# Residual spilled in pairs of rows, operand sums on VectorE and accumulators moved, in a two-layer decoder step

## What was changed

The residual is spilled in transfers of two rows and one block each for rows 0 to 9, issued as the output projection goes on, and in one transfer per block for the six last rows. The accumulators of the plain units move from the space of `h` to the slots 10 to 13 of the activations, and ScalarE's wait for the spill goes. The six operand sums of each layer (`T` 1 to 3 for two halves) and the second half of `T3` move from GpSimd to VectorE: one sum ahead of the taps of six steps of the plain units, `T3` behind them. GpSimd's order is then only weight loads there.

```diff
-        acc_v = lambda i, a, n: Hf(ACC_O + (2 * i + a) * (WB - 12), n)
-        acc2 = lambda i: Hf(ACC_O + 2 * i * (WB - 12), 2 * (WB - 12)).rearrange("p (a w) -> p a w", a=2)
+        plain_acc = lambda l: CT[l][:, 10:14, :].rearrange("p k w -> p (k w)").bitcast(F32)
+        acc_v = lambda l, i, a, n: plain_acc(l)[:, (2 * i + a) * (WB - 12):(2 * i + a) * (WB - 12) + n]
...
                 def P7(j):
                     E[j] = pair_of_banks((l, "E", j), next_pair())
                     p.wait_ge(*v_wsum.at(l, j, 3))
-                    p.wait_ge(*v_quad.at(l, "T3"))
-                    p.wait_ge(*g_sum.at(l, "T3"))
+                    p.wait_ge(*v_quad.at(l, "T3", 1))
...
                 def P6(j):
-                    p.wait_ge(*g_sum.at(l, "T", 2, 1))
+                    p.wait_ge(*v_quad.at(l, "T", 2, 1))
...
                 def P4(j):
-                    p.wait_ge(*g_sum.at(l, "T", 3, 1))
+                    p.wait_ge(*v_quad.at(l, "T", 3, 1))
...
             # ScalarE, taps
                     a.wait_ge(*filled.at(*key))
-                    a.wait_ge(*s_st[0].at(l))
...
             # VectorE
+            def row_sum(l, i, p):
+                v.wait_ge(*v_row.at(l, "n", KC - 1, p + 1))
+                v.wait_ge(*filled.at(l, "ss", "n", 2))
+                if i:
+                    v.wait_ge(*v_quad.at(l, "T", i, p))
+                x, y = ((x_quad(l, 0, p, 1), x_quad(l, 0, p, 0)), (x_quad(l, 8, p, 1), xsum(l, 0, p)), (x_quad(l, 8, p, 0), xsum(l, 1, p)))[i]
+                e.tensor_tensor(out=xsum(l, i, p), in0=x, in1=y, op=ALU.subtract).then_inc(*v_quad.up(l, "T", i + 1, p))
+
             def ffn(l):
                 behind, left = None, list(range(0, KC, 4))
+                sums_left = [(i, p) for p in range(2) for i in range(3)]
                 ffn_hist(l, 0)
                 for js, b in plain_steps():
...
                     for j in js:
...
+                        if not left and sums_left and (j, b) != (0, 1):
+                            row_sum(l, *sums_left.pop(0))
                         behind = taps(l, j, b, behind)
+                while sums_left:
+                    row_sum(l, *sums_left.pop(0))
                 v.wait_ge(*filled.at(l, "up", PLAIN - 1, 1, 2))
-                e.tensor_tensor(out=x_quad(l, 0, 0, 1), in0=x_quad(l, 8, 0, 1), in1=x_quad(l, 0, 0, 1), op=ALU.subtract).then_inc(*v_quad.up(l, "T3"))
+                for c in range(2):
+                    e.tensor_tensor(out=x_quad(l, 0, c, 1), in0=x_quad(l, 8, c, 1), in1=x_quad(l, 0, c, 1), op=ALU.subtract).then_inc(*v_quad.up(l, "T3", c))
...
             # GpSimd
             def ffn(l):
-                row_sums(l, 0)
-                row_sums(l, 1)
-                loads(4)
-                g.wait_ge(*filled.at(l, "up", PLAIN - 1, 1, 2))
-                e.tensor_tensor(out=x_quad(l, 0, 1, 1), in0=x_quad(l, 8, 1, 1), in1=x_quad(l, 0, 1, 1), op=ALU.subtract).then_inc(*g_sum.up(l, "T3"))
-                loads(2 * (PLAIN - 2))
+                loads(2 * PLAIN)
                 loads(2 * (FC - PLAIN) + (len(FGS) - 1) * HALF)
...
             # SyncE
-            def spill(l, b):
+            def spill(l, b, k, nk):
                 lo, hi = fb(l, b)
-                s.wait_ge(*v_res.at(l, "out", KC - 1, b))
-                e.dma_start(out=h_dram[:, :, lo:hi], in_=hv(h_t, 0, KC, lo, hi)).then_inc(*s_st[b].up(l, by=16))
+                s.wait_ge(*v_res.at(l, "out", k + nk - 1, b))
+                e.dma_start(out=h_dram[:, k:k + nk, lo:hi], in_=hv(h_t, k, nk, lo, hi)).then_inc(*s_st[b].up(*((l,) if k + nk == KC else (l, k)), by=16))
...
                 ffn_state(l, 0)
+                for k in range(0, KC - WTAIL, 2):
+                    for b in range(3):
+                        spill(l, b, k, 2)
                 for b in range(3):
-                    spill(l, b)
+                    spill(l, b, KC - WTAIL, WTAIL)
                 ffn_state(l, 1)
```

More of the change, by code:

```diff
@@ L362, in build_program @@
         Hb = lambda o, n: h_t[:, o:o + n // 2].bitcast(BF16)
-        acc_v = lambda i, a, n: Hf(ACC_O + (2 * i + a) * (WB - 12), n)
-        acc2 = lambda i: Hf(ACC_O + 2 * i * (WB - 12), 2 * (WB - 12)).rearrange("p (a w) -> p a w", a=2)
+        plain_acc = lambda l: CT[l][:, 10:14, :].rearrange("p k w -> p (k w)").bitcast(F32)
+        acc_v = lambda l, i, a, n: plain_acc(l)[:, (2 * i + a) * (WB - 12):(2 * i + a) * (WB - 12) + n]
+        acc2 = lambda l, i: plain_acc(l)[:, 2 * i * (WB - 12):2 * (i + 1) * (WB - 12)].rearrange("p (a w) -> p a w", a=2)
         wq = lambda l: WQMAX - 8 * l
@@ L1028, in taps @@
                     a.wait_ge(*filled.at(*key))
-                    a.wait_ge(*s_st[0].at(l))
                     if acc_free[i3] is not None:
                         a.wait_ge(*v_act.at(*acc_free[i3]))
-                    e.activation(out=acc_v(i3, i, n), in_=bank_of(key)[:, 2:2 + n], func=AF.Identity, scale=cs("ffw", (l * FC + j) * 6 + 3 * i + 2)).then_inc(*a_tap.up(l, j, i, b))
+                    e.activation(out=acc_v(l, i3, i, n), in_=bank_of(key)[:, 2:2 + n], func=AF.Identity, scale=cs("ffw", (l * FC + j) * 6 + 3 * i + 2)).then_inc(*a_tap.up(l, j, i, b))
                     if i == 0 and behind:
@@ L1042, in silu @@
                 a.wait_ge(*(v_tap.at(l, j, "sample") if b == 2 else v_tap.at(l, j, 0, b)))
-                e.activation(out=acc_v(i3, 0, hi - lo), in_=acc_v(i3, 0, hi - lo), func=AF.Silu).then_inc(*a_gate.up(l, "ffn", j, b))
+                e.activation(out=acc_v(l, i3, 0, hi - lo), in_=acc_v(l, i3, 0, hi - lo), func=AF.Silu).then_inc(*a_gate.up(l, "ffn", j, b))
             def copied_quad(l, name, j, out, bank):
@@ L1427, in taps @@
                             v.wait_ge(*v_tap.at(l, j, i, b, 1))
-                        ins = e.scalar_tensor_tensor(out=acc_v(i3, i, npr), in0=out[:, k:k + npr], scalar=cs("ffw", o + 3 * i + k), in1=acc_v(i3, i, npr), op0=ALU.mult, op1=ALU.add)
+                        ins = e.scalar_tensor_tensor(out=acc_v(l, i3, i, npr), in0=out[:, k:k + npr], scalar=cs("ffw", o + 3 * i + k), in1=acc_v(l, i3, i, npr), op0=ALU.mult, op1=ALU.add)
                         ins.then_inc(*v_tap.up(*((l, j, i, b, 1) if k else (l, j, i, b))))
@@ L1437, in taps @@
                 if b == 2:
-                    av = acc2(i3)
+                    av = acc2(l, i3)
                     v.wait_ge(*v_hist.at(l, "ffn", 0))
@@ L1446, in act @@
                 v.wait_ge(*(v_tap.at(l, j, "sample") if b == 2 else v_tap.at(l, j, 1, b)))
-                e.tensor_tensor(out=CT[l][:, j % 16, lo:hi], in0=acc_v(i3, 0, hi - lo), in1=acc_v(i3, 1, hi - lo), op=ALU.mult).then_inc(*v_act.up(l, j, b))
+                e.tensor_tensor(out=CT[l][:, j % 16, lo:hi], in0=acc_v(l, i3, 0, hi - lo), in1=acc_v(l, i3, 1, hi - lo), op=ALU.mult).then_inc(*v_act.up(l, j, b))
             def weight_sums(l, j, only=(1, 3, 2, 4)):
@@ L1730, in pool_weights @@
                 e.dma_start(out=wpl_v, in_=w_pool[l * 512:(l + 1) * 512, :].rearrange("(g c) d -> c g d", c=128)).then_inc(*s_wpl.up(l, by=16))
[L1732 to L1739, removed]
             def embedding(l):
```

## The computation

```python
# h: residual, D_MODEL = 2048, D_FF = 5632
h = h + concat([y_a, y_b, y_c]) @ w_out            # output projection
hn = rmsnorm(h, norm_ffn)
up = hn @ w_up                                     # (B, S, 2*D_FF)
upc, new_ffn = causal_dwconv(st_ffn, up, ffn_conv) # width 3
h = h + (silu(upc[..., :D_FF]) * upc[..., D_FF:]) @ w_down
```

## Where the time went without the edit

| what | value |
|---|---|
| time, median of 3 runs | 2991.01 us (2989.47 to 3313.22) |
| profiled execution, time | 2987.98 us |
| its span on the slowest core | 2986.4 us |
| PE busy | 2877.9 us (96%) |
| DVE busy | 1917.6 us (64%) |
| ACT busy | 963.2 us (32%) |
| POOL busy | 579.9 us (19%) |
| PE lines in the chain that ended last | L477 45%, L709 35%, L672 6% |
| DMA `wb<-w_up` in that chain | 2% |
| POOL `U` L1739 in that chain | 1% |

### Profiler output for the unedited kernel

How to read it: one execution, slowest core, us unless ns; L and a number is a source line. 1 busy time by engine, 2 the same in 40 slices (tenths; PEclk the granted TensorE clock), 3 DMA queues, 4 the chain that set the end, 5 groups by cost and what they waited for, 6 DMA issues and landing times.

```text
span 2986.4 us, 58893 instructions; the slowest of 8 cores (2977.9 to 2986.4 us)
## 1 busy us (share of the span) xinstructions
PE 2877.9 (96%) x22059; PEld 2069.6 (69%) x22059; DVE 1917.6 (64%) x3083; ACT 963.2 (32%) x1528; POOL 579.9 (19%) x765
## 2 busy tenths in 40 slices
PE   7899997899999999999999999979999999999997
PEld 4566664777777777776666666548777777777664
DVE  3475438776767776765544853477777777777556
ACT  4132122333223222245541412224222332223465
POOL 0130145100000000024322302440000000001631
PEclk9999998999999999999999999989999999999998
DMA  8645657477887787686356357664787877876833
GB/s 195 146 76 83 105 100 162 83 152 184 201 187 186 191 196 179 169 174 122 57 110 129 63 89 114 123 137 87 183 198 182 194 194 191 202 185 137 179 68 129
DMA packets 180389, 436.31 MB, mean 146 GB/s; under 512 B 40848, under 2 KB 76432, under 8 KB 180112
## 3 DMA queue, kind: packets, MB, share of 16 engines
q0 software_dynamic: 70016, 213.48, 42.4%
q1 hardware_dynamic: 105072, 212.10, 23.3%
q10 hardware_dynamic: 5024, 6.98, 0.8%
HBM read 535.62 MB, written 102.48 MB: 214 GB/s over the span
## 4 chain that ended last, share of the span: by engine, by line
PE 88%; DVE 4%; DMA 3%; issue 2%; ACT 1%; POOL 1%; SPq 0%; DVEq 0%; ACTq 0%; POOLq 0%
PE ps L477 45%; PE ps L709 35%; PE ps L672 6%; DMA wb<-w_up 2%; PE ps L578 2%; DVE xa L1394 1%; DVE xb L1394 1%; DMA h<-xT 1%; POOL U L1739 1%; DVE h L1573 0%; DMA wb<-w_in 0%; DVE wb L1464 0%; SPq L1821 0%; DMA xb<-U 0%; ACT L911 0%
## 5 line engine op out<-in xcount | busy, mean ns | idle before, releaser
L477 PE MATMUL ps<-xa,wb 128*128 128x364 bf16 (+7 forms) x4800 | 747.0, 315 | 38.8 <-DMA wb<-w_in 15.7
L477 PE MATMUL ps<-xb,wb 128*128 128x364 bf16 (+5 forms) x4800 | 739.6, 314 | 17.5 <-DVE xb L1394 11.8
L477 PEld LDWEIGHTS ps<-xa,wb 128*128 128x128 bf16 x4800 | 468.1, 98 | 298.9 <-issue 51.8
L477 PEld LDWEIGHTS ps<-xb,wb 128*128 128x128 bf16 x4800 | 468.7, 98 | 271.2 <-issue 24.7
L1495 DVE SCALAR_TENSOR_TENSOR h<-h,cstt 128x1056 f32<-128x1056 f32 (+1 forms) x328 | 425.9, 1298 | 66.5 <-ACT h L1083 48.6
L1046 ACT ACTIVATE h<-ps 128x540 f32<-128x540 f32 (+1 forms) x328 | 201.2, 614 | 768.5 <-PE ps L709 768.4
L1684 POOL DMA_DIRECT2D wb<-w_up x176 | 95.5, 543 | 1300.4 <-PE ps L709 1279.9
L709 PE MATMUL ps<-U,h 128*128 128x270 bf16 (+1 forms) x2624 | 332.0, 278 | 10.4 <-ACT h L1046 9.4
L709 PEld LDWEIGHTS ps<-U,h 128*128 128x128 bf16 x2624 | 257.0, 98 | 58.5 <-issue 11.2
L1083 ACT ACTIVATE h<-h,cstt 128x1072 f32<-128x1072 f32 (+1 forms) x164 | 192.8, 1176 | 291.7 <-DVE h L1473 284.0
L1473 DVE TENSOR_TENSOR h<-ps,h 128x540 f32<-128x540 f32 (+1 forms) x164 | 116.1, 708 | 221.1 <-PE ps L709 205.4
(11 more groups left out here) (164 smaller groups left out, 2763.2 us busy)
## 6 DMA issues: line engine op xcount, KB each, us to landing
wb<-w_up POOLq DMA_DIRECT2D x176, 512.0 KB, 8.0
wb<-w_in POOLq DMA_DIRECT2D x68, 512.0 KB, 7.4
h<-hspill SPq DMA_DIRECT2D x64, 536.0 KB, 5.7
hspill<-h SPq DMA_DIRECT2D x64, 536.0 KB, 5.0
h<-hspill SPq DMA_DIRECT2D x64, 520.0 KB, 5.8
hspill<-h SPq DMA_DIRECT2D x64, 520.0 KB, 4.0
wb<-w_down POOLq DMA_DIRECT2D x64, 512.0 KB, 9.0
wb<-w_out POOLq DMA_DIRECT2D x32, 512.0 KB, 6.2
```

Of the source, the lines that this page charges most:

```text
L477: ins = e.matmul(out, lhsT=lhs(k), rhs=rhs(k), start=first and k == ks[0], stop=key is not None and k == ks[-1])
```

## Timing with the edit

Faster: a run takes 1.3% less time than it did.

| what | before | after |
|---|---|---|
| time, median of 5 runs each | 2994.42 us (2989.47 to 3507.95) | 2954.03 us (2951.71 to 3079.94) |
| ratio, after to before | | 0.987, 95% interval 0.9848 to 0.9893 |
| profiled execution | 2987.98 us | 2951.71 us |
| mean granted clock, slowest core | 0.987 | 0.993 |

A forecast was written before the change was run, and what follows sets the result against it. TensorE was taken to bound the kernel, idling three times a layer: 6 + 5 + 6 = 17 us, plus about 2 for the clock, 19 a layer, 38 for two; 2991 - 38 = 2953 us, range 2938 to 2974.

The forecast's parts named there:

- Start of the up-projection: Up-projection starts 8.42 us after the output projection, waiting for a weight tile during the spill; some 6 us expected back.
- ScalarE's wait for the spill ahead of its accumulators: At the up-projection's start: removing the accumulators' wait for the spill was counted within the same some 6 us.
- Norm rows: Eight norm rows on VectorE fall from 14.01 to 4.14 us without GpSimd's sums; TensorE's 5.1 us wait should go.
- VectorE stays the tight engine and pays for its new sums: Between output projection and P6, VectorE gains six sums and one difference, 9.0 us, stays tight but starts earlier.
- The wait ahead of the seven products: TensorE's 9.37 us wait before the first seven-product step should shrink to 2 to 4 us.
- GpSimd's difference no longer slows the weight sums: Ahead of the seven products: GpSimd's slow difference leaves, so weight sums speed up; one reason for 9.37 shrinking to 2-4 us.
- GpSimd holding back the weight loads: Ahead of the seven products: GpSimd no longer delays the next weight loads; one reason for 9.37 shrinking to 2-4 us.
- VectorE's operand differences (`T3`), last in its order: Ahead of the seven products: these differences were to keep the remaining 2 to 4 us of the wait.
- The clock after the idle times: TensorE's lower clock after each idle, between output projection and P6: about 2 us a layer to be saved.
- No gap opened in the output projection: Spilling during the output projection adds transfers, but no TensorE gap was expected to open there; no size given.
- The strongest case for slower: Norm rows and spill did not delay TensorE; VectorE's extra 9 us lie on the path in both layers: 3009 us.

## Afterwards

### Why the prediction was right, and where a step of it was not

The forecast was 2953 us, from 19 us saved in each layer between the end of the output projection and P6, the second of the seven products and the first that takes an operand sum from `U`. Measured were 2954.03 us, and 20.8 and 17.8 us in these two stretches. The main cause is that GpSimd's operand sums no longer run beside VectorE: moving the sums alone shortened the two stretches by 26.0 us, spilling in pairs alone by 14.9 us, both together by 38.6 us of 151.8; and giving GpSimd six useless sums a layer on top of the change put the time back to 2987.09 us.

The forecast's four terms were 6 us at the start, 5 at the norm rows, 6 ahead of P6 and 2 for the clock. Measured were 5.6, 5.1, 5.6 and 4.7 us in layer 0, and 4.4, 4.5, 4.9 and 4.0 us in layer 1. So the mechanism held, but that the total came out within about 1 us is partly luck: the three waits gave 0.7 us less than forecast in layer 0 and 3.2 us less in layer 1, and the clock 2.7 and 2.0 us more.

- Start of the up-projection, 6 us to be had from the earlier spill: right. TensorE's first wait fell from 8.42 to 1.50 us in layer 0, and together with the shorter waits for weight tiles just behind it the idle time of this part from 10.3 to 4.7 us; in layer 1 from 10.6 to 6.2 us. The six weight loads issued there landed after a median of 19.1 us before, 10.9 us after, and 18.4 us with the sums moved but the spill whole. The same step also counted on ScalarE's wait for the spill ahead of its accumulators. That is worth nothing: the ratio to before is 0.996 with the accumulators moved beside a spill in pairs and 0.9961 without, and before the change the transfer it waited for had landed 31 us ahead of the first accumulator.
- Norm rows, 14.01 to 4.14 us, and with them TensorE's 5.1 us of waiting: right. They took 4.16 us, with the whole spill in flight too, and 14.20 us again as soon as GpSimd had sums to do; TensorE ran from 473.96 us through 240 matmuls without a wait.
- VectorE stays the tight engine and pays for its new sums: right in direction. Doing them twice cost 16.6 us for 15.2 us of work; leaving them out shortened the stretches by 5.6 us only (7.5 us as a mean over the cores).
- The wait ahead of the seven products, 9.37 us to 2 to 4 us: right in size in layer 0, 3.78 us (and 8.20 + 1.07 to 3.31 + 1.06 us in layer 1), with one of its reasons right and two wrong. Right: GpSimd's difference no longer slows the weight sums. One of them took 4.57 us beside it and takes 0.69 us now, and everything in VectorE's order comes earlier. Wrong: GpSimd holding back the weight loads was no part of it. In the trace before, VectorE, done with the taps ahead, waited 0.18 us for that load, and 0.65 us in layer 1. Wrong too: VectorE's operand differences (`T3`), last in its order, were to keep the rest. P6 does not wait for them. It waits for ScalarE's snapshot of the first product, behind the SiLU that needs VectorE's last taps: the taps ended at 534.17 and now at 515.12 us, the snapshot at 535.28 and 516.23 us, and P6 started at 535.80 and 516.59 us.
- The clock after the idle times, 2 us a layer: this term was mis-sized. The matmuls of the stretch took 51.55 us before and 46.84 us after, 4.7 us, at a granted clock of 0.85 against 1.00; in layer 1 it was 4.0 us, at 0.87 against 0.95. There P6 still takes 3.65 us for 16 matmuls, at the lower level, where the same group takes 1.98 us later on.
- No gap opened in the output projection: right. Its weight loads landed after 9.4 us in place of 6.2, and TensorE waited for them once, 0.7 us.

The strongest case for slower, 3009 us, had VectorE's added work on the path and no gain from the norm rows or the spill. The first half is right: with each sum done twice the kernel took 2968.29 us. But the added 9.0 us replaced a loss of 9.9 us at the norm rows and more at the weight sums and the products of the plain units, and VectorE starts the whole earlier.

### What to carry to other kernels

An "idle" helper engine is not free: between the output projection and P6 of layer 0 VectorE was busy 64.4 us with seven sums and differences on GpSimd and 51.9 us with them on itself, 9.0 us of work included, so each of them had cost it 3 us, against 1.3 us for doing it. What waited were the VectorE instructions with both inputs in SBUF. Look at the least, median and most of a VectorE line: a median of 0.585 us with a maximum of 4.27 us, the length of a GpSimd instruction, is the mark of it. When a spill has a stage ahead of it in which TensorE doesn't wait, issue it in small pieces there, so that the first weights of the next stage do not queue with it; and when a part is left out to price it, compare the stretch itself, for other instructions may run faster without it: leaving out the sums took 14.8 us off the kernel but 5.6 us off the stretches. And check the bracket behind a waiting instruction against the waits in its program: here it named the `T3` differences, for which P6 does not wait.

### What had not been expected of the hardware

- Matmuls whose moving operand is a quarter lying closely packed in `U` are slower than those over the same size within the wider rows of `xa`: 2.03 against 2.00 us for 16 of 270 columns, in every unit, whether the weights lie in `wb` or in `h`. Why was not tried.
- The spread was one-sided. Beside VectorE's work GpSimd's twelve sums took 3.69 to 4.06 us each in the trace before, with little spread, while VectorE's norm rows took 0.58 to 4.27 us and lost 9.9 us in one set of eight. With sums on both engines, GpSimd's reached 5.16 us, so it can lose as well. GpSimd's sums without VectorE at work beside them were not measured.
- Between two sums of GpSimd only few of VectorE's instructions with two SBUF inputs got in. The eight norm rows began 1.1 us into 12.2 us of GpSimd's sums and took 14.01 us in place of 4.16.
